# Modulation products in four column groups, attention scores two units ahead, and three extra products a unit, in a two-layer diffusion trunk

## The chip, the cores and the metric

The kernel runs on one core of one Trainium2 chip. The metric is the device time of one execution in microseconds. The core has five engines with an instruction queue each: TensorE (PE, with its weight loads shown apart as PEld), VectorE (DVE), ScalarE (ACT), GpSimd (POOL) and SyncE (SP, which here only issues transfers). They meet through semaphores alone.

## The reference

Two layers, each with a token mixer and an expert layer (PEER), over 640 tokens of width 1024: 128 context tokens (tile 0) and 512 latent tokens (tiles 1 to 4). The parts that the change touches are these two:

```python
mod = (jax.nn.silu(c) @ w_mod[l] + b_mod[l])[:, None, :]      # and the same with c_ctx: two rows of 6 x 1024
sh1, sc1, g1, sh2, sc2, g2 = jnp.split(mod, 6, axis=-1)
h = layer_norm(x) * (1.0 + sc1) + sh1
...
s = jnp.einsum('bqhmd,bkhmd->bhmqk', qb, k).astype(jnp.float32) * scale   # differential attention, 4 heads x 2 maps
a = jax.nn.softmax(s, axis=-1)
w = (a[:, :, 0] - lam * a[:, :, 1]).astype(v.dtype)
return jnp.einsum('bhqk,bkhd->bqhd', w, v)
...
s = jnp.einsum('bqhgd,bkhd->bhgqk', qb, k).astype(jnp.float32) * scale    # grouped-query attention, 8 heads
a = jax.nn.softmax(s, axis=-1).astype(v.dtype)
return jnp.einsum('bhgqk,bkhd->bqhgd', a, v)
```

A latent tile attends to 640 keys (512 latent, 128 cached), the context tile to its own 128.

## The kernel before

Each engine's program is written out by hand, in order, and runs that order; only the semaphores tie them. `Fori(0, LAYERS)` runs the layer twice. All weights come through `ring`, four slots of 128x2048 floats (1 MB each), which SP loads one after the other; a slot is loaded again when the last product that reads it is done.

**Modulation.** `w_mod` takes 24 slots a layer, of 256 output columns each: 8 at the start of the layer (`MOD1`) and 16 in the attention (`MOD2`), four for each latent tile. `modulation` (L545) multiplies the two condition vectors `cnds` (2 columns of weights on PE) with a slot, as a group of eight products over the 1024 inputs, whose sum stands on two partitions of PSUM. After four slots ACT copies the two rows of 1024 to `mrow` (`mod_rows`, L980), and `mod_columns` (L549) turns them into columns with 16 small matmul records.

**Attention.** `attend(t, nk)` stands in each engine's program and works through eight units of a tile: units 0 to 3 are the heads of the differential attention with two maps each, units 4 to 7 are two heads each of the grouped-query attention. For a unit u:

- PE `scores(u)` (L695): the two maps' scores, in banks 0 to 2 for even u and 3 to 5 for odd u;
- DVE `maxima(u)` (L1451, L1453): the maximum of each row and from it the bias of the exponential;
- ACT `exps(u)` (L1098): two exponentials of 640 columns with their sums, into `prob`;
- DVE `weights_of(u)`: the reciprocal of the sums, and for u below 4 the combination of both maps in `wd` (L1461 to L1469); for u from 4 the reciprocal alone (L1459);
- PE `turn_probs(u, m)` (L533): five transposes of 128x128, into bank 6 and, for the fifth, bank 0 or 3 (map 0), or into two banks of the unit's own scores (map 1, u from 4 alone);
- ACT `probs_out(u, m)` (L1110, L1111): the transposed probabilities to `pT` in SBUF, four and then the fifth;
- PE `values(u)` (L529): five or ten products with V, into bank 7;
- DVE `outputs(u)` (L1475, L1479): the result to `oall`.

In the trace one float32 product on PE is two records, and a transpose is one. A tile begins with ACT's copy `qcur` (L1089), which waits for the last `values` of the tile before. Latent tiles also have the modulation of four slots behind `scores(0)`. The order before is, on PE, `scores(u+1)`, `turn_probs(u)`, `values(u-1)`; on DVE `weights_of(u)`, `maxima(u+1)`, `outputs(u-1)`; on ACT `probs_out(u)`, `exps(u+1)`.

## Time and profile before

| | us |
|---|---|
| three runs, median (lowest, highest) | 5257.39 (5252.84 to 5262.58) |
| the profiled execution, its own time | 5252.15 |
| its span, first to last instruction | 5250.0 |
| one latent tile of the attention, eight of them | 65.4 to 66.0 |
| the context tile of the attention, two of them | 24.3 |

The span holds the layer twice. Each layer spends some 290 us in the attention, and more than half of its time in the expert layer, which the change leaves as it is. A record of PE in the rows has a length that reaches beyond the start of the next one, since products are pipelined; how long a stream takes is read from its start and the start of what follows.

### The profile page before, as it was taken

The numbers are of one execution on the slowest core, as the hardware profiler recorded it, in microseconds if no ns is written. First come the engines' busy times: TensorE is split into PE (matmuls) and PEld (weight loads), VectorE is DVE, ScalarE is ACT, GpSimd is POOL, SyncE is SP. The second block draws the span as 40 slices with busy tenths as digits, with TensorE's granted clock in tenths as the row PEclk, the third lists the DMA queues.
The fourth block names the chain that finished last, engine by engine and source line by source line (L and its number), as shares of the span: only waits on it lengthen the run. The fifth ranks groups of instructions, "written<-read, shape, count | busy, mean of one in ns | idle before, by whom it ended". The sixth has DMA issues, their size and how long they took to land.

```text
span 5250.0 us, 66283 instructions
## 1 busy us (share of the span) xinstructions
PE 4261.5 (81%) x23486; PEld 3636.6 (69%) x23486; DVE 3611.4 (69%) x6242; ACT 1406.2 (27%) x1999; POOL 1879.5 (36%) x1075
## 2 busy tenths in 40 slices
PE   7988799723479999999889888997144899999996
PEld 5955588613369888988778556885133798889885
DVE  2323313779979999999951333236999799999998
ACT  3233311211233332332232333111122333233331
POOL 2200000000058777887621000000000787778774
PEclk9988899867789999999989888998577899999998
DMA  4111111202289999999831211112023999999996
GB/s 172 62 56 64 68 67 71 73 24 72 64 294 408 397 366 370 405 399 361 326 132 62 81 64 52 72 65 71 10 83 86 349 404 384 369 375 408 391 369 239
DMA packets 326674, 1074.36 MB, mean 205 GB/s; under 512 B 25344, under 2 KB 123696, under 8 KB 275824
## 3 DMA queue, kind: packets, MB, share of 16 engines
q0 software_dynamic: 151168, 552.73, 27.6%
q1 hardware_dynamic: 75536, 464.03, 22.7%
q10 hardware_dynamic: 99808, 55.58, 3.6%
q8 instruction: 86, 1.41, 0.1%
q14 instruction: 76, 0.62, 0.0%
HBM read 1012.72 MB, written 59.51 MB: 204 GB/s over the span
## 4 chain that ended last, share of the span: by engine, by line
DVE 38%; PE 32%; DVEq 8%; issue 8%; POOL 8%; ACT 3%; DMA 2%; ACTq 0%; SPq 0%
PE PS L529 14%; DVE acc L1734 9%; POOL got L504 8%; DVE ring_lo L1708 6%; DVEq L1735 5%; PE PS L538 5%; PE PS L539 5%; PE PS L540 5%; DVE got L1731 5%; DVE ohB L1684 3%; PE PS L533 2%; DVE wtmp L1715 2%; DMA got<-u_rows,sidx 1%; ACT hT L975 1%; ACT prob L1098 1%
## 5 line engine op out<-in xcount | busy, mean ns | idle before, releaser
L504 POOL DMA_INDIRECT got<-u_rows,sidx x512 | 883.0, 1725 | 1980.8 <-ACT hT_hi L1247 1797.8
L504 POOL DMA_INDIRECT got<-v_rows,sidx x512 | 876.6, 1712 | 282.8 <-DVE acc L1734 188.6
L1253 ACT CAST ring_hi<-ring 128x2048 fp32r<-128x2048 f32 x256 | 489.3, 1913 | 1234.0 <-DMA ring<-weights 1227.0
L538 PE MATMUL PS<-hT_hi,ring_hi 128*128 128x384 f32 x2048 | 687.8, 336 | 55.1 <-DVE ring_lo L1708 55.1
L540 PE MATMUL PS<-hT_hi,ring_lo 128*128 128x384 f32 x2048 | 687.8, 336 | 0.0
L539 PE MATMUL PS<-hT_lo,ring_hi 128*128 128x384 f32 x2048 | 686.9, 335 | 0.0
L1734 DVE SCALAR_TENSOR_TENSOR acc<-got,weight,acc 128x1024 f32<-128x1024 f32 x512 | 657.6, 1284 | 37.1 <-issue 13.2
L538 PE MATMUL PS<-ring_hi,W_hi 128*128 128x512 f32 x1536 | 611.0, 398 | 87.8 <-DVE W_lo L1721 87.8
L1731 DVE SCALAR_TENSOR_TENSOR got<-got,hT 128x1024 f32<-128x1024 f32 x512 | 604.4, 1219 | 25.0 <-issue 19.2
L1708 DVE TENSOR_TENSOR ring_lo<-ring,ring_hi 128x2048 fp32r<-128x2048 f32 x256 | 586.8, 2293 | 29.8 <-issue 29.3
L539 PE MATMUL PS<-ring_lo,W_hi 128*128 128x512 f32 x1536 | 605.8, 394 | 0.0
L540 PE MATMUL PS<-ring_hi,W_lo 128*128 128x512 f32 x1536 | 605.4, 394 | 0.0
L538 PEld LDWEIGHTS PS<-hT_hi,ring_hi 128*128 128x128 f32 x2048 | 386.2, 189 | 60.4 <-DVE ring_lo L1708 55.5
L538 PEld LDWEIGHTS PS<-ring_hi,W_hi 128*128 128x128 f32 x1536 | 292.1, 190 | 163.5 <-DVE W_lo L1721 90.9
L539 PEld LDWEIGHTS PS<-hT_lo,ring_hi 128*128 128x128 f32 x2048 | 386.0, 188 | 4.8
L540 PEld LDWEIGHTS PS<-hT_hi,ring_lo 128*128 128x128 f32 x2048 | 385.8, 188 | 0.0
L533 PE MATMUL PS<-const,idx 128*128 128x128 f32 x18 | 5.4, 439 | 424.7 <-DVE idx L1664 424.7
L540 PEld LDWEIGHTS PS<-ring_hi,W_lo 128*128 128x128 f32 x1536 | 292.4, 190 | 62.4
L539 PEld LDWEIGHTS PS<-ring_lo,W_hi 128*128 128x128 f32 x1536 | 292.5, 190 | 58.3
L533 PEld LDWEIGHTS PS<-const,idx 128*128 128x128 f32 x18 | 3.0, 212 | 426.0 <-DVE idx L1664 426.0
L877 PE MATMUL PS<-ohB,ohA 128*128 128x128 f32 x1536 | 223.9, 290 | 90.9 <-DVE ohB L1684 90.9
L877 PEld LDWEIGHTS PS<-ohB,ohA 128*128 128x128 f32 x1536 | 188.5, 194 | 126.6 <-DVE ohB L1684 126.0
(250 smaller groups left out, 7819.0 us busy)
## 6 DMA issues: line engine op xcount, KB each, us to landing
ring<-weights SPq DMA_DIRECT2D x392, 1024.0 KB
gate_matrix<-stg ACTq DMA_DIRECT2D x12, 4096.0 KB, 15.9
G<-gate_matrix SPq DMA_DIRECT2D x128, 384.0 KB
got<-u_rows,sidx POOLq DMA_INDIRECT x512
got<-v_rows,sidx POOLq DMA_INDIRECT x512
x_wait<-x POOLq DMA_DIRECT2D x2, 2560.0 KB, 24.1
x_mix<-x_wait ACTq DMA_DIRECT2D x2, 2560.0 KB, 9.4
lnr<-lnrows POOLq DMA_DIRECT2D x4, 1024.0 KB, 4.7
```

The costliest lines, as they stand in the source:

```text
L504: pool.indirect_dma_start(out=got[:, n % GB, :], out_offset=None, in_=u_rows[:, :] if phase % 2 == 0 else v_rows[:, :], in_offset=bass.Ind ...
L529: last = mm(out, a, b, start=(n == 0), stop=(n == len(pairs) - 1))
L538: mm(out, a_hi, b_hi, start=first, stop=False)
L539: mm(out, a_hi, b_lo, start=False, stop=False)
L540: return mm(out, a_lo, b_hi, start=False, stop=final)
L877: last = mm(bank(4 + u, k * P, k * P + P), ohA[:, u, k, :], ohB[:, u % 2, k, :], start=True, stop=True)
L1253: nc.scalar.copy(ring_hi[:, s, :], ring[:, s, :]).then_inc(hi_ready, 1)
L1684: last = ts_(ohB[:, u % 2, k, :], iota, idxT[:, 1, token], idxT[:, 2, token], ALU.is_equal, ALU.mult)
L1708: tt(ring_lo[:, s, :], ring[:, s, :], ring_hi[:, s, :].bitcast(F32), ALU.subtract).then_inc(split_ready, 1)
L1731: stt(b3, b3, 1.0, hs, ALU.mult, ALU.mult, accum_out=pick16[:, c:c + 1]).then_inc(got_used, 1)
L1734: stt(acc[:, s, :], buf, weight16[:, c:c + 1], acc[:, s, :], ALU.mult, ALU.add).then_inc(got_used, 1)
L1735: dve.drain()
```

## The change

The modulation's products go to four groups of 32 columns of PE: chunk c of the inputs to group c % 4, whose sum stands on PSUM partitions 32g to 32g+31. `cnds` is padded with zeros to 32 columns, ACT copies all 128 partitions to `mrow`, and `mod_columns` adds the four groups by a product with `sel`, a constant that has ones at rows 32g and 32g+1. In the attention PE does scores two units ahead, DVE does `maxima(u+1)` before `weights_of(u)`, ACT does `exps(u+1)` before `probs_out(u)`. The fifth transpose of map 0 goes to bank 7 and is copied first, with a semaphore of its own, `fifth_ready`, on which `values` waits, because it writes bank 7 too. `keep_warm` puts three float32r products of 512 columns into bank 6 ahead of the transposes of units 1 to 7, in latent tiles; nothing reads them. `otmp` is moved to make room.

```diff
-        cnds, o = at("cnds", [KC, 2], o)
+        cnds, o = at("cnds", [KC, 32], o)
...
-            return (bank(6), bank(b, 0, P)) if m == 0 else (bank(b + 2), bank(b + 1, 0, P))
+            return (bank(6), bank(7, 0, P)) if m == 0 else (bank(b + 2), bank(b + 1, 0, P))
...
-                    group(out, [(cnds[:, c, :], w[:, c, :]) for c in range(KC)]).then_inc(mod_full, 1)
+                    for c in range(KC):
+                        g = c % 4
+                        last = mm(out[32 * g:32 * g + 32, :], cnds[:, c, :], w[:, c, :], start=(c < 4), stop=(c >= 4))
+                    last.then_inc(mod_full, 1)
...
-                        last = mm(out[:, 2 * k:2 * k + 2], mrow[0:2, k * P:k * P + P], ident[0:2, 0:2],
+                        last = mm(out[:, 2 * k:2 * k + 2], mrow[:, k * P:k * P + P], const[:, C_SEL:C_SEL + 2],
...
-                    modulation(MOD1 + k, PS[0:2, 256 * k:256 * k + 256])
+                    modulation(MOD1 + k, PS[:, 256 * k:256 * k + 256])
...
+                def keep_warm(out):
+
+                    for _ in range(WARM):
+                        mm(out, h_hi[:, 0, 0:P], h_hi[:, 0, 0:512], start=True, stop=True)
+
...
-                            pe.wait_ge(pT_ready, base_t + turn_group(u - 2, 0 if u < 6 else 1) + 1)
+                            if u >= 6:
+                                pe.wait_ge(pT_ready, base_t + turn_group(u - 2, 1) + 1)
...
                         if m == 0:
-                            pe.wait_ge(w_ready, base + u + 1)
                             if u >= 1:
                                 pe.wait_ge(pT_ready, base_t + turn_group(u, 0))
+                                if nk == 5:
+                                    keep_warm(bank(6))
+                            pe.wait_ge(w_ready, base + u + 1)
...
+                        if nk == 5:
+                            pe.wait_ge(fifth_ready, (l * (NT - 1) + t - 1) * UNITS + min(u + 2, UNITS))
...
+                    scores(1)
                     for u in range(UNITS):
-                        if u + 1 < UNITS:
-                            scores(u + 1)
+                        if u < 4:
+                            scores(u + 2)
                         for m in range(1 if u < 4 else 2):
                             turn_probs(u, m)
                         if u >= 1:
                             values(u - 1)
+                        if 4 <= u < UNITS - 2:
+                            scores(u + 2)
...
-                    nc.scalar.copy(mrow[0:2, :], src).then_inc(mrow_ready, 1)
+                    nc.scalar.copy(mrow[:, :], src).then_inc(mrow_ready, 1)
...
-                            nc.scalar.copy(pT[:, u % 2, m, 0:4, :].rearrange("p k n -> p (k n)"), four)
-                            nc.scalar.copy(pT[:, u % 2, m, 4, :], fifth).then_inc(pT_ready, 1)
+                            last = nc.scalar.copy(pT[:, u % 2, m, 4, :], fifth)
+                            if m == 0:
+                                last.then_inc(fifth_ready, 1)
+                            nc.scalar.copy(pT[:, u % 2, m, 0:4, :].rearrange("p k n -> p (k n)"), four).then_inc(pT_ready, 1)
...
                     for u in range(UNITS):
+                        if u + 1 < UNITS:
+                            exps(u + 1)
                         for m in range(1 if u < 4 else 2):
                             probs_out(u, m)
-                        if u + 1 < UNITS:
-                            exps(u + 1)
...
                     for u in range(UNITS):
-                        weights_of(u)
                         if u + 1 < UNITS:
                             maxima(u + 1)
+                        weights_of(u)
                         if u >= 1:
                             outputs(u - 1)
```

On DVE, in a latent tile, the stretch from the combination of unit 1 to that of unit 2. `smx` and `nbias` are `maxima`, `rinv` to `wd` are `weights_of`, `oall` is `outputs`. Before:

```order
L1469 SCALAR_TENSOR_TENSOR wd<-prob,rinv 128x640
L1448 REGISTER_ALU
L1451 TENSOR_REDUCE smx<-PS 128x2 [waits s_full]
L1453 TENSOR_SCALAR nbias<-smx 128x2
L1475 ISA [waits o_full]
L1475 COPY oall<-PS 128x128
L1461 RECIPROCAL rinv<-rsum 128x2 [waits p_ready]
L1463 TENSOR_TENSOR rneg<-rinv,lamw 128x1
L1465 TENSOR_SCALAR prob<-prob,rneg 128x640
L1468 ISA
L1469 SCALAR_TENSOR_TENSOR wd<-prob,rinv 128x640 [waits t_full]
```

And now:

```order
L1492 SCALAR_TENSOR_TENSOR wd<-prob,rinv 128x640
L1498 ISA [waits o_full]
L1498 COPY oall<-PS 128x128
L1471 REGISTER_ALU
L1474 TENSOR_REDUCE smx<-PS 128x2 [waits s_full]
L1476 TENSOR_SCALAR nbias<-smx 128x2
L1484 RECIPROCAL rinv<-rsum 128x2 [waits p_ready]
L1486 TENSOR_TENSOR rneg<-rinv,lamw 128x1
L1488 TENSOR_SCALAR prob<-prob,rneg 128x640
L1491 ISA
L1492 SCALAR_TENSOR_TENSOR wd<-prob,rinv 128x640 [waits t_full]
```

The maximum stood between the combination and the wait for `o_full`; now that wait follows the combination directly, and the maximum stands behind it.

On PE, in a latent tile, the step of unit 5. The `kT,qcur` rows are scores (of unit 6 before, of unit 7 now), `const,prob` are the transposes of unit 5, `V,pT` the values of unit 4, and `h_hi` in the second block the extra products. Before:

```order
L682 REGISTER_ALU [waits p_ready]
L695 MATMUL PS<-kT,qcur 128x128 [waits pT_ready]
L695 MATMUL PS<-kT,qcur 128x512
L695 MATMUL PS<-kT,qcur 128x256
L694 REGISTER_ALU
L695 MATMUL PS<-kT,qcur 128x384 [waits tail_full]
L703 REGISTER_ALU
L533 MATMUL PS<-const,prob 128x128 [waits pT_ready,w_ready]
L533 MATMUL PS<-const,prob 128x128 x9
L529 MATMUL PS<-V,pT 128x64 [waits o_ready,pT_ready]
L529 MATMUL PS<-V,pT 128x64 x9
```

And now:

```order
L681 MATMUL PS<-h_hi 128x512 [waits pT_ready]
L681 MATMUL PS<-h_hi 128x512 x2
L719 REGISTER_ALU
L536 MATMUL PS<-const,prob 128x128 [waits w_ready]
L536 MATMUL PS<-const,prob 128x128 x9
L532 MATMUL PS<-V,pT 128x64 [waits fifth_ready,o_ready,pT_ready]
L532 MATMUL PS<-V,pT 128x64 x9
L694 REGISTER_ALU [waits p_ready]
L707 MATMUL PS<-kT,qcur 128x128 [waits pT_ready]
L707 MATMUL PS<-kT,qcur 128x512
L707 MATMUL PS<-kT,qcur 128x256
```

The scores moved from ahead of the transposes to behind the values, and are those of one unit further on; the values wait for the fifth copy of their own step's transposes too.

On ACT, at the same step, two exponentials (`prob`) and the copies of two maps (`pT`). Before:

```order
L1110 COPY pT<-PS 128x512 [waits o_full,t_full]
L1111 COPY pT<-PS 128x128
L1103 REGISTER_ALU
L1110 COPY pT<-PS 128x512 [waits t_full]
L1111 COPY pT<-PS 128x128
L1092 REGISTER_ALU
L1098 ACTIVATE prob,rsum<-PS,nbias 128x640 [waits t_full,mx_ready]
L1098 ACTIVATE prob,rsum<-PS,nbias 128x640
```

And now:

```order
L1118 ACTIVATE prob,rsum<-PS,nbias 128x640 [waits t_full,mx_ready]
L1118 ACTIVATE prob,rsum<-PS,nbias 128x640
L1123 REGISTER_ALU
L1130 COPY pT<-PS 128x128 [waits o_full,t_full]
L1133 COPY pT<-PS 128x512
L1123 REGISTER_ALU
L1130 COPY pT<-PS 128x128 [waits t_full]
L1133 COPY pT<-PS 128x512
```

The exponentials of the next unit now stand ahead of the copies of this one, and of each map the fifth block is copied first.

## Rows read from the trace of the kernel before

**Rows 1.** Sums by stretch: us, busy (records) of PE, PEld, DVE, ACT, POOL; clock, DMA, GB/s

```profile
301.60:325.90 24.30, 14.78 (x68) 11.08 (x68) 11.46 (x47) 11.10 (x47) 0.00 (x0) 0.55 0.12 49
457.00:522.70 65.70, 55.09 (x324) 37.54 (x324) 23.39 (x51) 23.51 (x59) 0.00 (x0) 0.87 0.18 64
```

**Rows 2.** PE, one latent tile: start, us, line, operation, records [idle before <-released by]

```profile
458.07 2.51 PE L695 MATMUL PS<-kT,qcur 64*128 64x128 f32 x8 [1.45 <-ACT qcur L1089]
460.51 15.80 PE L529 MATMUL PS<-ring,cnds 128*2 128x256 f32 x64
477.49 1.94 PE L552 MATMUL PS<-const,mrow 2*128 2x2 f32 x16 [1.18 <-ACT mrow L984]
479.36 1.45 PE L695 MATMUL PS<-kT,qcur 64*128 64x128 f32 x8
481.75 1.33 PE L533 MATMUL PS<-const,wd 128*128 128x128 f32 x5 [0.93 <-DVE wd L1469]
...
488.62 2.34 PE L529 MATMUL PS<-V,pT 128*128 128x128 f32 x10
...
498.94 0.77 PE L533 MATMUL PS<-const,wd 128*128 128x128 f32 x5 [2.17 <-DVE wd L1469]
499.54 1.28 PE L529 MATMUL PS<-V,pT 128*128 128x128 f32 x10
...
502.48 1.31 PE L533 MATMUL PS<-const,prob 128*128 128x128 f32 x10 [0.28 <-DVE rinv L1459]
...
507.65 2.34 PE L529 MATMUL PS<-V,pT 128*128 128x64 f32 x20
...
515.62 1.31 PE L533 MATMUL PS<-const,prob 128*128 128x128 f32 x10 [0.83 <-DVE rinv L1459]
```

**Rows 3.** DVE in order of time, unit 3 of that tile

```profile
493.36 1.48 DVE L1451 TENSOR_REDUCE smx<-PS 128x2 f32<-128x1280 f32 x1
494.92 0.17 DVE L1453 TENSOR_SCALAR nbias<-smx 128x2 f32<-128x2 f32 x1
...
496.82 0.17 DVE L1461 RECIPROCAL rinv<-rsum 128x2 f32<-128x2 f32 x1 [1.00 <-ACT prob L1098]
...
498.80 1.49 DVE L1451 TENSOR_REDUCE smx<-PS 128x2 f32<-128x1280 f32 x1
...
500.96 0.29 DVE L1475 COPY oall<-PS 128x128 f32 x1 [0.43 <-PE PS L529]
```

**Rows 4.** ACT in order of time, around unit 4, and the next tile's start

```profile
500.22 0.27 ACT L1111 COPY pT<-PS 128x128 f32<-128x128 f32 x1
500.56 0.79 ACT L1098 ACTIVATE prob<-PS,nbias 128x640 f32<-128x640 f32 x1
...
502.02 0.20 ACT L1098 ACTIVATION_READ_ACCUMULATOR prob<-PS,nbias 128x1 f32 x1
...
522.65 1.04 ACT L1089 COPY qcur<-qT 128x1024 f32 x1 [4.82 <-PE PS L529]
```

**Rows 5.** Stretches of that tile, PE alone: us, busy (records), granted clock, DMA, GB/s

```profile
460.50:464.20 3.70, 3.70 (x11) 0.50 0.00 0
...
481.30:491.50 10.20, 7.84 (x33) 0.50 0.00 0
491.50:522.70 31.20, 25.69 (x199) 0.99 0.00 0
```

**Rows 6.** PE, last slot of the first modulation, layer 0

```profile
47.99 3.62 PE L529 MATMUL PS<-ring,cnds 128*2 128x256 f32 x16 [0.72 <-DMA ring<-weights]
```

**Rows 7.** DVE and ACT behind the first modulation, layer 1

```profile
2656.84 0.17 DVE L1335 TENSOR_SCALAR var<-mv 128x5 f32<-128x5 f32 x1
...
2658.35 0.21 ACT L964 ACTIVATE std<-var 128x5 f32<-128x5 f32 x1
```

**Rows 8.** PE in the expert layer, two float32r products of 512 columns in a row

```profile
2611.47 0.39 PE L538 MATMUL PS<-ring_hi,W_hi 128*128 128x512 f32 x1
...
2611.70 0.39 PE L539 MATMUL PS<-ring_lo,W_hi 128*128 128x512 f32 x1
```

More of the change, by code:

```diff
@@ L74 @@
 TURN_GROUPS = 12
+WARM = 3
 N_T = NT * TURN_GROUPS
@@ L96 @@
 N_GATHER = PHASES * P
-C_ID, C_IOTA, C_COS, C_SIN, C_NSIN, C_ROPEC, C_ROPES, C_ONE, C_LAM, C_BASE = 0, 128, 256, 384, 512, 640, 768, 896, 1024, 1028
-NCONST = 1030
+C_ID, C_IOTA, C_COS, C_SIN, C_NSIN, C_ROPEC, C_ROPES, C_ONE, C_LAM, C_BASE, C_SEL = 0, 128, 256, 384, 512, 640, 768, 896, 1024, 1028, 1030
+NCONST = 1032
 def layer_at(l, per_layer, n):
@@ L193, in trunk @@
         mtmp, t = at("mtmp", [T], t)
-        otmp, t = at("otmp", [2, 256], t)
         oall, _ = at("oall", [NT, D], z_at)
@@ L200, in trunk @@
         lnr, t = at("lnr", [2, D], t)
+        otmp, t = at("otmp", [2, 256], t)
         assert t <= f_at
@@ L274, in trunk @@
         kv_stored = sem("kv_stored")
+        cond_clear = sem("cond_clear")
         cond_ready = sem("cond_ready")
@@ L305, in trunk @@
         t_full = sem("t_full")
+        fifth_ready = sem("fifth_ready")
         pT_ready = sem("pT_ready")
@@ L729, in attend @@
                         for k in range(4):
-                            modulation(MOD2 + k, PS[0:2, 1536 + 256 * k:1792 + 256 * k], t - 1)
+                            modulation(MOD2 + k, PS[:, 1536 + 256 * k:1792 + 256 * k], t - 1)
                         mod_columns(l * N_COL + t + 2, bank(6, 0, 16))
+                    scores(1)
                     for u in range(UNITS):
-                        if u + 1 < UNITS:
-                            scores(u + 1)
+                        if u < 4:
+                            scores(u + 2)
                         for m in range(1 if u < 4 else 2):
@@ L955, in _ @@
             act.wait_ge(setup, 48)
-            A(cnds[:, :, :], cnd[:, :, :], ACT.Silu).then_inc(cond_ready, 1)
+            act.wait_ge(cond_clear, 1)
+            A(cnds[:, :, 0:2], cnd[:, :, :], ACT.Silu).then_inc(cond_ready, 1)
             used = lamw[:, 11:12]
@@ L983, in mod_rows @@
                         act.wait_ge(col_full, n)
-                    nc.scalar.copy(mrow[0:2, :], src).then_inc(mrow_ready, 1)
+                    nc.scalar.copy(mrow[:, :], src).then_inc(mrow_ready, 1)
                 for n in range(2):
-                    mod_rows(layer_at(l, N_MOD, 4 * n + 4), layer_at(l, N_COL, n) if n else None, PS[0:2, 1024 * n:1024 * n + 1024])
+                    mod_rows(layer_at(l, N_MOD, 4 * n + 4), layer_at(l, N_COL, n) if n else None, PS[:, 1024 * n:1024 * n + 1024])
                 root(0, NT)
@@ L1109, in probs_out @@
                         else:
-                            nc.scalar.copy(pT[:, u % 2, m, 0:4, :].rearrange("p k n -> p (k n)"), four)
-                            nc.scalar.copy(pT[:, u % 2, m, 4, :], fifth).then_inc(pT_ready, 1)
+                            last = nc.scalar.copy(pT[:, u % 2, m, 4, :], fifth)
+                            if m == 0:
+                                last.then_inc(fifth_ready, 1)
+                            nc.scalar.copy(pT[:, u % 2, m, 0:4, :].rearrange("p k n -> p (k n)"), four).then_inc(pT_ready, 1)
                     exps(0)
                     if nk == 5:
-                        mod_rows(l * N_MOD + 8 + t * 4, l * N_COL + t + 1, PS[0:2, 1536:2560])
+                        mod_rows(l * N_MOD + 8 + t * 4, l * N_COL + t + 1, PS[:, 1536:2560])
                     for u in range(UNITS):
+                        if u + 1 < UNITS:
+                            exps(u + 1)
                         for m in range(1 if u < 4 else 2):
                             probs_out(u, m)
-                        if u + 1 < UNITS:
-                            exps(u + 1)
                     act.wait_ge(o_full, base + UNITS)
@@ L1308, in _ @@
             reduce = nc.vector.tensor_reduce
+            nc.vector.memset(cnds[:, :, :], 0.0).then_inc(cond_clear, 1)
             dve.wait_ge(setup, 48)
@@ L1824, in constants @@
     base = [layer * EXPERTS for layer in range(LAYERS)]
+    sel = np.eye(32)[:, 0:2]
     parts = [np.eye(P), np.tile(n, (P, 1)), cos, sin, -sin, rc, rs, np.ones((P, P)), np.tile(lam, (P, 1)),
-             np.tile(base, (P, 1))]
+             np.tile(base, (P, 1)), np.tile(sel, (4, 1))]
     table = np.concatenate(parts, 1).astype(np.float32)
```

## The prediction

> **What bounds the attention now.** I read the sums by stretch first. A latent tile takes 65.7 us, in which PE is busy 55.1, DVE 23.4 and ACT 23.5, at a clock of 0.87; the context tile takes 24.3 at 0.55 [rows 1]. There are eight latent tiles (65.4 to 66.0 us) and two context tiles. PE looks like the bound, so I went on to PE in order of time [rows 2]. The tile starts at 456.98 with the copy of q (the one before the row at 522.65 in [rows 4], a tile of 65.67 us earlier), scores 0 follow at 458.07, and then 15.8 us belong to the modulation, 64 records without a gap. After 1.2 us of waiting for ACT's copy come the small products (477.49), scores 1 (479.36), and at 481.75 the transposes of unit 0. From there to those of unit 7 (515.62) it is 33.87 us, and 7.03 more to the tile's end.
>
> Within the units two things bound it. Up to unit 3 PE waits: 2.17 us ahead of the transposes at 498.94, for DVE's combination. DVE's own rows show why [rows 3]: the maximum begins at 493.36 and the bias ends at 495.09; then DVE waits for ACT's exponentials until 496.82; the combination ends at 498.9, and the next maximum begins. The step is 5.44 us: 1.73 (maximum and bias), 1.73 (the exponentials, [rows 4]: 500.56 to 502.22 is 1.66, and the handing over), 1.98 (from the reciprocal to the next maximum). PE's transposes and values lie under it. From unit 5 PE is the bound: transposes, 20 records of values in 2.34 us and scores of 1.45 follow each other, a step of 4.4 us (502.48 to 515.62 is three of them, 13.14).
>
> **The modulation.** A slot is 16 records in 3.62 us with its tail, at full clock [rows 6]; without the tail 3.45, or 0.216 a record. In four groups the records of different groups may run at once. Bounds: all four at once gives 3.45 / 4 = 0.87 a slot; the fastest steady stream of small float32 products that the tile shows, 20 records in 2.34 [rows 2] (at 507.65), is 0.117 a record and gives 1.87. Nearest is a stream that already runs in parts of the array: scores 1 takes 1.45 for 8 records of 64 input rows [rows 2], whose two maps stand in different halves of the rows. Its 2560 columns, at the modulation's 0.216 for 256, would take 2.16 in series; it has an efficiency of 2.16 / 1.45 / 2 = 0.75 of two at once. With that share of four, 0.87 / 0.75 = 1.16; I take 1.3.
>
> The Trainium skill (TensorE: Matmul & The Clock Gate, Measured speedup vs the span model) gives 3.07 times for four row tiles and 2.38 times for three column tiles. By the first a slot would be an estimated 1.12 us here, by its ratio for columns about the same; no run here shows four column groups yet. The Trainium skill (TensorEngine Tiling, Key Properties) also says that a change of tiling mode drains PE, which speaks against the change. It names no time; were a drain the tail of a stream, 3.62 - 3.45 = 0.17 [rows 6], into the groups and out of them, an estimated 0.34 a tile would be added, 3 us in all. No row here separates such a drain.
>
> In a tile the modulation starts at half clock, until 464.2 [rows 5]. Counted from the copy of q at 456.98: scores 0 end at 3.5; 3.7 us at half clock do 1.85 of the 5.2 us of products, and the rest takes 3.35: end at 10.55. ACT's copy and the handing over, as now, 1.15; the small products 1.94: 13.65. Scores 1, between 1.45 and 2.51 [rows 2]: 15.65. Now DVE's order counts: maximum 1 (1.7) stands ahead of combination 0 (2.0), where before the combination ran beside scores 1. The transposes of unit 0 begin at 19.4, before at 24.8: **5.4 us earlier**. With no half clock behind scores 0 it would be 17.0.
>
> **The order of the units.** Each step is followed from one transposes' start to the next, at full clock, from [rows 2] to [rows 4].
>
> - Unit 0 to 1: maximum 2 (1.7), combination 1 (2.0): 3.7. No output stands between them yet.
> - Unit 1 to 2, 2 to 3: DVE has put the wait for `values(u-1)` between combination and maximum, and `values(u-1)` now stands behind the transposes of u and the copy of their fifth block. So transposes 0.77, fifth copy with the handing over 0.35, values 1.28, output with the wait for it 0.3, maximum and bias 1.7, combination 2.0: 6.4 each. What was hidden under maximum and exponentials lies bare, against a saving of the exponentials alone.
> - 3 to 4: the same without the combination, which is a reciprocal: 4.6.
> - 4 to 5: ACT does the exponentials of unit 5 ahead of the copies of unit 4, so the fifth copy comes 1.9 us after the transposes' start, not 1.1; then values 3 (1.28), and only then scores 6 (1.45), maximum 6 (1.72), reciprocal: 6.5.
> - 5 to 6: the same with values of 2.34: 7.5.
> - 6 to 7: no scores are left: 1.9, values 2.34, output 0.5, reciprocal: 4.85. The end, as now, 7.0.
>
> That is 3.7 + 12.8 + 4.6 + 6.5 + 7.5 + 4.85 = 39.95 against 33.87: **6.1 us later**. Scores two units ahead give nothing for units 6 and 7, since there they are behind the values. The three extra products are 0.227 us each [rows 8], 0.68 a unit; they lie ahead of the wait for DVE, which is longer than that at each step (some 1.2 to 2 us), so I cost them at nothing. Without that cover they would cost 0.68 x 7 x 8 = 38 us, and at half clock they are 1.3 each unit and can delay the transposes.
>
> **The sum.** A latent tile: -5.4 + 6.1 = +0.7, eight times +6. The clock: PE's work is now on the path of every unit, so a stretch at half clock, which before cost little up to unit 3, costs in full: transposes 0.77 to 1.33, values 1.28 to 2.34 [rows 2], 1.6 a unit, and some 3.5 in a step from unit 4. Before, one such stretch of 10.2 us [rows 5] follows the small products. I expect it shorter now, as scores 1 and 2 stand back to back and the extra products fill, but allow 0.5 us a tile for one: +4. Context tiles: the same order, with shorter operations; the steps from unit 4 lose, the first gains, +1.5 each: +3. The first modulation: in layer 0 PE waits for the slot's transfer [rows 6], so only its own 3.6 us behind the last slot shorten, and PE, idle in between, may then be at half clock: -1. In layer 1 what follows waits for DVE's variance (2657.01) and ACT's table load that the late copy holds up until 2658.35 [rows 7]: -1.3. Together 6 + 4 + 3 - 2.3 = **+10.7 us** on 5252.15, 5262.9. The profiled execution is 5.2 below the median of the runs, so I predict a median of **5268 us**.
>
> **The rivals.**
> 1. *Faster: the groups run fully at once and the clock stays up.* Scores 1 and 2 back to back and the extra products speak for the clock; the two stretches at half clock in this tile against [rows 5]. At 0.87 a slot the modulation is 3.5 us, 1.85 of it in the 3.7 us at half clock, and ends at 8.85; with scores 1 of 1.45 unit 0 starts at 17.1, 2.3 earlier than in the forecast, and the 0.5 is gone: 2.8 a tile, 22 in all, 5246; without the half clock at the start 1.85 less again, 5231. It decides from where unit 0's transposes begin less than 18.7 us into a tile with the steps above: then a latent tile is shorter than now.
> 2. *The clock is the bound.* The new order has 1.2 to 2 us of idle time on PE in each unit. If PE falls to half clock in the middle of the units once more, for some 10 us as now, that is two steps at +1.6 to +3.5, 5 us a tile: +40, 5308. Against it: from 491.5 on in this tile the clock is 0.99, with idle times of up to 2.17 us [rows 2, 5].
> 3. *Groups side by side only as fast as the stream of small products*, 1.87 a slot: 2.3 a tile, +18: 5286.
> 4. *The groups do not run at once at all*, 3.45 a slot: 8.6 a tile, +69: 5337. The row halves of the scores speak against it.
>
> **How the numbers follow.** My forecast (gain and loss nearly cancel; its own range 5244 to 5284) 0.40; rival 1 0.28; rival 2 0.16; rival 3 0.12; rival 4 0.04. A measurement of this kernel can tell about 0.2%, 10.5 us, from no change: 5247 to 5268. Of the forecast 0.05 lies below that, 0.19 within and 0.16 above, since it stands at the upper edge; of rival 1 0.23 below and 0.05 within; the others above. Faster 0.28, same 0.24, slower 0.48. The range 5228 to 5310 leaves out rival 4 and the far ends of 1 and 2.
>
> **What would show it.** Modulation: 64 records of 32 weight columns in 6 to 8 us a tile, half clock at its start included, and the small products at about 11.7 us. Order: on DVE an idle time ahead of `oall`, ended by PE, of some 2 us in units 1 and 2 and of 3 from unit 4, in place of that ahead of `rinv`, ended by ACT; steps of 6.4 and 7.5. The extra products followed by idle time that DVE ends. I am wrong if the steps of units 1 to 3 stay under 5.8, if a slot takes less than 1 us, or if the clock in latent tiles leaves 0.8 to 0.95.

## The result, and the profile after

| | us |
|---|---|
| before, six runs beside the changed kernel, median (lowest, highest) | 5256.52 (5252.84 to 5262.58) |
| changed, six runs | 5276.40 (5271.51 to 5279.59) |
| ratio, with its 95% interval | 1.0037 (1.0024 to 1.005) |
| profiled execution of the changed kernel, its span | 5276.72, 5274.6 |

The changed kernel is slower by 0.4%, 19.9 us where 10.7 were forecast. The sums by stretch, for the context tile, the first latent tile of layer 0 and the third (the columns are those of [rows 1]):

```profile
302.30:327.90 25.60, 14.85 (x68) 11.12 (x68) 10.84 (x47) 11.15 (x47) 0.00 (x0) 0.56 0.11 47
327.90:397.60 69.70, 55.91 (x345) 41.15 (x345) 23.18 (x51) 23.68 (x59) 0.00 (x0) 0.82 0.16 61
463.70:529.00 65.30, 49.59 (x345) 35.98 (x345) 23.04 (x51) 23.66 (x58) 0.00 (x0) 0.92 0.15 64
```

The third tile takes 65.3 us against 65.7 in [rows 1], though PE is busy for 5.5 us less: what the modulation gave up stands now as idle time in the units. The first tile takes 4.2 us more than before (65.4), at a clock of 0.82. PE in order of time, in the third tile, which begins at 463.7:

```profile
467.22 4.50 PE L551 MATMUL PS<-ring,cnds 128*32 128x256 f32 x64
472.95 1.95 PE L558 MATMUL PS<-const,mrow 128*128 128x2 f32 x16 [1.23 <-ACT mrow L1004]
474.82 3.93 PE L707 MATMUL PS<-kT,qcur 64*128 64x128 f32 x16
480.34 0.77 PE L536 MATMUL PS<-const,wd 128*128 128x128 f32 x5 [1.58 <-DVE wd L1492]
...
490.61 0.77 PE L536 MATMUL PS<-const,wd 128*128 128x128 f32 x5 [1.90 <-DVE wd L1492]
491.82 1.35 PE L532 MATMUL PS<-V,pT 128*128 128x128 f32 x10 [0.45 <-ACT pT L1130]
493.10 1.45 PE L707 MATMUL PS<-kT,qcur 64*128 64x128 f32 x8
494.48 0.97 PE L681 MATMUL PS<-h_hi 128*128 128x512 f32 x3
497.27 0.76 PE L536 MATMUL PS<-const,wd 128*128 128x128 f32 x5 [1.82 <-DVE wd L1492]
...
508.53 1.31 PE L536 MATMUL PS<-const,prob 128*128 128x128 f32 x10 [1.00 <-DVE rinv L1482]
510.41 2.42 PE L532 MATMUL PS<-V,pT 128*128 128x64 f32 x20 [0.56 <-ACT pT L1130]
512.76 1.45 PE L707 MATMUL PS<-kT,qcur 64*128 64x128 f32 x8
514.14 0.97 PE L681 MATMUL PS<-h_hi 128*128 128x512 f32 x3
516.10 1.31 PE L536 MATMUL PS<-const,prob 128*128 128x128 f32 x10 [1.00 <-DVE rinv L1482]
```

Against [rows 2] the modulation takes 4.5 us in place of 15.8, and the transposes of unit 0 start 16.7 us into the tile in place of 24.8. The first step is shorter (3.5 for 5.8), each one behind it longer: 490.61 to 497.27 is 6.7, where before it was 5.4, and 508.53 to 516.10 is 7.6. DVE's rows of the same unit say what it waits for:

```profile
493.32 0.29 DVE L1498 COPY oall<-PS 128x128 f32 x1 [2.76 <-PE PS L532]
493.52 1.48 DVE L1474 TENSOR_REDUCE smx<-PS 128x2 f32<-128x1280 f32 x1
495.08 0.17 DVE L1476 TENSOR_SCALAR nbias<-smx 128x2 f32<-128x2 f32 x1
495.16 0.16 DVE L1484 RECIPROCAL rinv<-rsum 128x2 f32<-128x2 f32 x1
...
496.33 0.89 DVE L1492 SCALAR_TENSOR_TENSOR wd<-prob,rinv 128x640 f32<-128x640 f32 x1
```

In [rows 3] the wait of this unit was 1.00 us, ahead of `rinv`, ended by ACT. Now it is 2.76 us, ahead of `oall`, ended by PE; the scores that the maximum reads were ready before this wait began (PE's scores at 486.37), but the maximum stands behind it. The exponentials follow the bias with no wait left ahead of `rinv`.

### The profile page after: what moved, and what is told of

The parts are those of the page before. It is cut to its first block, busy times and chain, and to the rows that moved or that the text cites. A ratio compares the mean times of both kernels' runs of the same rounds, so it can differ in the third digit from the quotient of the medians.

```text
span 5274.6 us, 66567 instructions
## 1 busy us (share of the span) xinstructions
PE 4219.6 (80%) x23654; PEld 3640.2 (69%) x23654; DVE 3607.1 (68%) x6243; ACT 1407.9 (27%) x1999; POOL 1891.6 (36%) x1075
## 4 chain that ended last, share of the span: by engine, by line
PE 35%; DVE 34%; DVEq 9%; POOL 9%; issue 8%; ACT 3%; DMA 2%; ACTq 0%; SPq 0%
PE PS L532 11%; DVE acc L1757 9%; POOL got L507 9%; PE PS L541 6%; PE PS L542 6%; PE PS L543 6%; DVEq L1758 5%; DVE ring_lo L1731 5%; DVE ohB L1707 3%; DVE got L1754 2%; PE PS L536 1%; PE PS L707 1%; DVE wtmp L1738 1%; ACT hT L995 1%; DVEq L1475 1%
## 5 line engine op out<-in xcount | busy, mean ns | idle before, releaser
L541 PE MATMUL PS<-hT_hi,ring_hi 128*128 128x384 f32 x2048 | 687.8, 336 | 55.1 <-DVE ring_lo L1731 55.1
L1474 DVE TENSOR_REDUCE smx<-PS 128x2 f32<-128x1280 f32 (+1 forms) x80 | 101.8, 1273 | 255.6 <-PE PS L707 255.6
```

Of the source, the lines that this page charges most:

```text
L541: mm(out, a_hi, b_hi, start=first, stop=False)
```

## The experiments

One latent tile of layer 0 stands for each kernel, the second for e1, e3 and e5, the third for the others: where unit 0's transposes start, the seven steps between the transposes of units 0 to 7, the tile's length and its granted clock, read from the traces; and the median time of the kernel with its ratio to the runs of before made beside it. Tiles of one run differ with the clock: the first three of a layer take 65.3 to 69.7 us in the changed kernel, 75.6 to 81.0 in e4, 55.6 to 57.4 in e7, 52.1 to 55.1 in e9, 53.1 to 58.4 in e11. The runs of before beside them have medians of 5250.7 to 5258.5, so a difference of two kernels that were not run side by side (the changed one; e1, e2, e4, e5; e3, e6, e7, e8; e9, e10, e11) is safe to some us only.

```
kernel                unit 0  steps                          tile   clock  median   ratio (95% interval)
before                 24.8   5.8 6.0 5.4 3.5 4.0 4.8 4.3    65.7   0.87   5256.5
changed                16.7   3.5 6.7 6.7 4.8 6.5 7.6 5.1    65.3   0.92   5276.4   1.0037 (1.0024-1.0050)
e1 groups only         13.2   5.8 5.9 5.4 3.5 4.0 4.8 4.3    55.1   0.84   5180.8   0.9860 (0.9843-0.9876)
e5 e1 + extra          14.0   6.0 5.3 5.4 4.0 4.5 5.5 4.2    57.3   0.86   5190.9   0.9879 (0.9863-0.9896)
e4 order, one group    27.0   3.5 6.7 6.7 4.8 6.5 7.6 5.0    75.6   0.93   5362.2   1.0208 (1.0191-1.0225)
e2 no extra            16.7   3.7 8.5 7.8 6.4 7.5 7.6 6.7    77.1   0.68   5346.8   1.0176 (1.0159-1.0193)
e3 old DVE order       14.1   5.5 8.4 7.1 5.5 8.5 9.0 6.0    71.2   0.88   5310.2   1.0101 (1.0083-1.0119)
e6 max two ahead       16.7   4.2 5.0 5.0 3.1 5.8 7.6 5.0    61.4   0.86   5228.1   0.9947 (0.9930-0.9963)
e7 mixed order         13.2   7.6 6.3 5.1 3.1 3.9 4.9 4.4    55.6   0.87   5188.5   0.9865 (0.9848-0.9881)
e8 e7 + extra          13.7   7.5 5.1 5.0 3.1 4.7 5.7 4.3    56.2   0.89   5193.8   0.9879 (0.9862-0.9895)
e9 late outputs        14.2   5.4 3.9 4.1 3.1 3.9 4.9 4.4    53.6   0.88   5158.3   0.9823 (0.9807-0.9839)
e10 e9 + at start      12.6   5.7 4.4 4.1 3.1 3.9 4.9 4.4    52.9   0.89   5150.5   0.9809 (0.9792-0.9825)
e11 e1 + at start      12.8   5.4 5.5 5.8 3.5 4.0 4.8 4.3    55.0   0.90   5180.3   0.9861 (0.9844-0.9878)
```

**e1, the groups alone.** Scores, transposes, values, maxima, exponentials, copies and the fifth block's bank stand as before, and there are no extra products; the groups stay.

```diff
                     for u in range(UNITS):
-                        if u < 4:
-                            scores(u + 2)
+                        if u + 1 < UNITS:
+                            scores(u + 1)
...
-                        if u + 1 < UNITS:
-                            maxima(u + 1)
                         weights_of(u)
+                        if u + 1 < UNITS:
+                            maxima(u + 1)
```

> The modulation in four groups as in the changed kernel, the attention in the order of the kernel before, without extra products. My theory (the groups gain 11 us a latent tile and the new order gives them back): the 64 records take about 4.5 us in place of 15.8, so unit 0's transposes start at about 13.5 us into a tile in place of 24.8, and the units take 33.9 us as before: latent tiles of 54 to 56 us, eight times -10 to -11, a time of about 5165 to 5180 us. Rival (the clock): the modulation was what brought PE to full clock, and without its 16 us of products the units run at half clock for longer; the steps from unit 4, where PE is the bound, then cost up to 3.5 us more each, the tiles take 60 to 63 us and the time is 5210 to 5235. Second rival (the tile is bound by something else, such as the four slots of weights a tile): tiles stay at 65 us and the time at 5255.

PE and the sum of one tile:

```profile
382.10 4.19 PE L551 MATMUL PS<-ring,cnds 128*32 128x256 f32 x64
```

```profile
378.60:433.70 55.10, 44.56 (x324) 34.49 (x324) 23.48 (x51) 23.55 (x59) 0.00 (x0) 0.84 0.19 76
```

5180.8: the whole gain of the groups, 10.5 us a tile, stands, and the steps are those of before. Both rivals fall. One half of the change is thus worth -74 us (against 5254.8, the runs of before beside it), and the other half gives it all back.

**e5, the same with the extra products.**

```diff
-                            pe.wait_ge(w_ready, base + u + 1)
                             if u >= 1:
                                 pe.wait_ge(pT_ready, base_t + turn_group(u, 0))
+                                if nk == 5:
+                                    keep_warm(bank(6))
+                            pe.wait_ge(w_ready, base + u + 1)
```

> As the kernel with the groups alone, with the three extra products a unit put ahead of the wait for DVE's weights in units 1 to 7 of a latent tile; the order of the units is that of the kernel before. If the extra products bring the clock up and lie under the wait for DVE in units 1 to 3 (2.2 us), but are bare in units 4 to 7, where that wait is 0.3 to 0.8 us: up to 4 x 0.5 = 2 us a tile more than without them, +16 us. Rival (clock): where the kernel with the groups alone shows half clock in the units, they win it back, and this kernel is the faster by 10 to 30 us.

+10 us, where up to 16 were expected. From unit 3 on they are bare in the steps (4.0, 4.5 and 5.5 for 3.5, 4.0 and 4.8), where the wait for DVE is shorter than they last. The two stretches of attention are 9.9 and 9.8 us longer than e1's, 20 in all; outside them this trace is 8 us shorter than e1's, within what e12 below shows to be chance.

**e4, the order alone.**

```diff
-                    for c in range(KC):
-                        g = c % 4
-                        last = mm(out[32 * g:32 * g + 32, :], cnds[:, c, :], w[:, c, :], start=(c < 4), stop=(c >= 4))
-                    last.then_inc(mod_full, 1)
+                    group(out, [(cnds[:, c, 0:2], w[:, c, :]) for c in range(KC)]).then_inc(mod_full, 1)
```

> The modulation as one group on two partitions as in the kernel before, with the attention's new order and the extra products. My theory: the 64 records take 15.8 us in place of 4.5, all else as in the changed kernel: latent tiles of 66 + 11 = 77 us, a time of 5276 + 90 = 5366; and against the kernel before +110, which is the price of the new order (steps +6 a tile) and of scores 1 and 2 and maximum 1 ahead of unit 0 (+4 to +5 a tile) and of the context tiles (+3). Rival (the order costs little by itself, and the loss comes from the clock that a short modulation leaves behind): tiles of 69 to 71 us, a time of 5290 to 5310.

5362.2, within 4 us of it: order and extra products cost 107 us, and the groups are worth 86 in this order, 74 in the old one. Its longest latent tile is the third of layer 1 (81.0 us at a clock of 0.82).

**e2, without the extra products.**

```diff
-WARM = 3
+WARM = 0
```

> The changed kernel without the three extra products a unit. In its trace they lie ahead of idle times of 0.5 to 1.9 us in units 1 to 6, which DVE ends, and are bare only in unit 7. My theory (they cost nothing and hold nothing that matters): -0.7 us a tile, -5 us, about 5271. Rival (they hold the clock): without them the latent tiles, whose units run at full clock now, show half clock between unit 1 and unit 5; at 1.6 us for each unit up to 3 and 3.5 from unit 4 a stretch of 10 us costs 5 us a tile, +40 us: about 5316.

5346.8: the rival is right, and more so than it said: 70 us. PE in two units of one tile, and the sums of the tile and of a stretch in it:

```profile
508.50 2.47 PE L532 MATMUL PS<-V,pT 128*128 128x128 f32 x10 [0.45 <-ACT pT L1130]
510.90 1.76 PE L707 MATMUL PS<-kT,qcur 64*128 64x128 f32 x8
515.16 1.30 PE L536 MATMUL PS<-const,wd 128*128 128x128 f32 x5 [2.50 <-DVE wd L1492]
516.91 2.47 PE L532 MATMUL PS<-V,pT 128*128 128x128 f32 x10 [0.45 <-ACT pT L1130]
```

```profile
478.40:555.50 77.10, 58.25 (x324) 46.17 (x324) 23.13 (x51) 23.77 (x59) 0.00 (x0) 0.68 0.14 54
...
515.10:525.30 10.20, 7.49 (x33) 6.86 (x34) 1.92 (x4) 3.81 (x10) 0.00 (x0) 0.50 0.00 0
```

The values take 2.47 in place of 1.35, and they stand in the chain of every unit, as the prediction had it of a stretch at half clock. The new order without its extra products costs 166 us (5346.8 against e1's 5180.8); with them 96.

**e3, DVE's order put back** in the changed kernel:

```diff
                     for u in range(UNITS):
+                        weights_of(u)
                         if u + 1 < UNITS:
                             maxima(u + 1)
-                        weights_of(u)
```

> The changed kernel with DVE's order put back: the weights of unit u, then the maximum of u+1, then the outputs. My theory (the loss is the wait for the values that DVE has between combination and maximum) says that steps 1 to 2 and 2 to 3 fall from 6.7 to the 5.4 of DVE and ACT in turn, since the wait for the values now lies under ACT's exponentials, that step 0 to 1 rises from 3.5 to 5.4 and unit 0 starts 1.5 us earlier; from unit 4 ACT's exponentials of the next unit, which stand ahead of its copies, then come after a later maximum, so that steps 5 to 6 and 6 to 7 rise to 8.4 and 6.8. Together a tile of 64 to 65 us, a time of 5262 to 5276: DVE's order alone doesn't repair it. Rival (ACT's order, not DVE's, is what costs): steps 1 to 2 and 2 to 3 stay at 6.4 to 6.7 and the time is 5276 or above.

Missed by both theories: 5310.2, slower than the changed kernel. PE's rows show the wait that I had forgotten up to unit 3:

```profile
426.72 1.35 PE L532 MATMUL PS<-V,pT 128*128 128x128 f32 x10 [2.56 <-ACT pT L1130]
...
434.11 1.35 PE L532 MATMUL PS<-V,pT 128*128 128x128 f32 x10 [2.82 <-ACT pT L1130]
```

The values wait 2.6 to 2.8 us for the fifth copy, which ACT does behind the exponentials of the next unit; these now wait for a maximum behind the combination. ACT's order needs DVE's: with DVE's put back alone it is worse. No run puts back ACT's order alone.

**e6, the maximum two ahead.** On DVE alone:

```diff
+                    maxima(1)
                     for u in range(UNITS):
-                        if u + 1 < UNITS:
-                            maxima(u + 1)
                         weights_of(u)
+                        if u < 4:
+                            maxima(u + 2)
                         if u >= 1:
                             outputs(u - 1)
+                        if 4 <= u < UNITS - 2:
+                            maxima(u + 2)
```

> The changed kernel with one thing moved: on DVE the maximum of unit u+2 stands directly behind the weights of u and ahead of the outputs of u-1, for u below 4; all else as changed. My theory (the wait for the values stands ahead of the maximum and holds up the chain) says that the maximum no longer waits for it, so that steps 1 to 2 and 2 to 3 fall from 6.7 to about 5.0, which is then PE's own row of transposes 0.8, wait for the fifth copy 0.45, values 1.35, scores 1.45 and extra products 0.96; step 3 to 4 falls from 4.8 to 4.0; the steps from 4 on stay. -4 us a tile, eight times -32, context tiles -2: about 5242. Rival (the wait for the fifth copy and PE's order set the step, wherever the maximum stands): the steps stay at 6.4 or more, and the time at 5276.

The steps are 5.0 as worked out, and the gain of 48 us is more than the 34 expected: step 4 to 5 fell too, 6.5 to 5.8, and the first latent tiles of the layers, 69.7 and 69.0 us in the changed kernel, take 61.3 and 61.5 here, like the others. DVE in that order:

```profile
469.52 1.48 DVE L1474 TENSOR_REDUCE smx<-PS 128x2 f32<-128x1280 f32 x1
...
472.37 0.29 DVE L1498 COPY oall<-PS 128x128 f32 x1 [1.12 <-PE PS L532]
472.58 0.15 DVE L1484 RECIPROCAL rinv<-rsum 128x2 f32<-128x2 f32 x1
```

The wait for the values is 1.12 us, not 2.76: the maximum fills the rest. This one place was half of the 96 us that order and extra products cost (5276.4 against e1's 5180.8).

**e7 and e8, a mixed order**: up to unit 4 two ahead, from unit 5 as before, e7 without the extra products. On PE, and likewise on DVE and ACT:

```diff
                     for u in range(UNITS):
-                        if u < 4:
-                            scores(u + 2)
+                        if 1 <= u < 4:
+                            scores(u + 2)
+                        elif 5 <= u < UNITS - 1:
+                            scores(u + 1)
                         for m in range(1 if u < 4 else 2):
                             turn_probs(u, m)
+                        if u == 0:
+                            scores(2)
                         if u >= 1:
                             values(u - 1)
-                        if 4 <= u < UNITS - 2:
-                            scores(u + 2)
```

> The modulation in four groups and no extra products; up to unit 4 scores and maximum two units ahead of the weights, with the outputs behind the maximum; from unit 5 on PE, DVE and ACT in the order of the kernel before; unit 0's weights ahead of maximum 1 and its transposes ahead of scores 2. My theory (order before costs 5.4 us a step, as maximum, exponentials and combination follow each other; with the maximum done beside the exponentials the step is DVE's own 1.98 + 1.72 + 0.3 = 4.0): steps 5.5, 4.0, 4.0, 3.5 and then 4.0, 4.8, 4.3 as before, a tile 3.5 to 4 us shorter than with the groups alone, eight times: about 5150 against 5181. Rival (clock): with steps bound by DVE and 1 us of PE idle in each, PE falls to half clock in the units, as in the changed kernel without the extra products, where tiles took 74 to 77 us; then PE's own row of about 3.6 us a step becomes 6.5: a time of 5190 to 5230.

> As the kernel with the mixed order, with the three extra products ahead of the transposes of units 1 to 7 in latent tiles. If the clock is full without them they only cost: up to unit 3 PE's row is then 3.6 + 1.0 = 4.6 us against DVE's 4.0, +0.6 a step, and from unit 4, where PE is the bound, +0.5 to +0.7 a step: +3.5 us a tile, about 5180. If the clock falls without them they win: 10 to 50 us faster than the mixed order alone.

Missed: 5188.5, no better than e1. The steps were 5.1, not 4.0, since the output of `values(u-1)` still stood ahead of the next reciprocal; and step 0 to 1 was 7.6, since DVE's maximum 2 waits 2.24 us for scores 2 (it starts at 455.03), which e7 has behind the transposes of unit 0, in a stretch at a clock of 0.67 (451 to 459). The rival's half clock reaches into the next step (0.72 from 459 to 465, a step of 6.3 for 5.1), and from 465 the clock is 1.00; the time is a little below the rival's range. With the extra products (e8) it is 5 us more, within what the intervals leave open.

**e9, the outputs later**, and scores 2 ahead of unit 0's transposes again:

```diff
-                        if 1 <= u < 4:
+                        if u < 4:
                             scores(u + 2)
...
-                        if u == 0:
-                            scores(2)
...
                         if u >= 2:
+                            outputs(u - 2)
                             dve.wait_ge(t_full, base_t + u - 1)
                         stt(wd[:, b, 0:w], prob[:, b, 0, 0:w], rinv[:, u % 4, 0:1], prob[:, b, 1, 0:w],
...
+                        if u == 4:
+                            outputs(2)
...
-                        if u >= 1:
+                        if u >= 4:
                             outputs(u - 1)
```

> The mixed order (groups, no extra products) with one wait moved: DVE copies out the values of unit u-2 inside the weights of u, between the product of the second map and the combination, no longer ahead of the reciprocal; scores 2 stand ahead of the transposes of unit 0 again. In the mixed order the step of 5.1 was transposes 0.8, wait for the fifth copy 0.35, values 1.35, output 0.3, weights 2.0 with the handing over, a closed chain. My theory says that with the output behind the first half of the weights 1.1 of this lies beside the values: steps 1 to 2 and 2 to 3 of 4.1 in place of 5.1, step 3 to 4 as it was, step 0 to 1 of 5.7 in place of 7.6: 3 to 4 us a tile less than the mixed order, about 5160. Rival (the clock: where PE idles less it is no better, since half clock holds the scores and the first steps): a tile of 55 us, the time at 5180, no better than the groups alone.

```profile
457.02 0.55 DVE L1492 TENSOR_SCALAR prob<-prob,rneg 128x640 f32<-128x640 f32 x1
457.76 0.29 DVE L1503 COPY oall<-PS 128x128 f32 x1 [0.18 <-issue]
457.97 0.88 DVE L1497 SCALAR_TENSOR_TENSOR wd<-prob,rinv 128x640 f32<-128x640 f32 x1
458.82 1.49 DVE L1478 TENSOR_REDUCE smx<-PS 128x2 f32<-128x1280 f32 x1
```

5158.3, 30 us less than e7, or 22 if each is set against the runs of before beside it; the ratios lie apart either way. The step, 4.1 from one combination to the next (453.85 to 457.97), is DVE's own work but for 0.19 us that its maximum waits for PE's scores at 454.91. Step 0 to 1 fell from 7.6 to 5.4 with the other edit; the two were not tried apart.

**e10 and e11, extra products at the tile's start**, five ahead of scores 0 and five ahead of the small products, on e9 and on e1, none in the units:

```diff
+                    if nk == 5:
+                        keep_warm(bank(6))
                     pe.wait_ge(qcur_ready, l * NT + t + 1)
...
+                        keep_warm(bank(6))
                         mod_columns(l * N_COL + t + 2, bank(6, 0, 16))
```

> As the late outputs, with five extra products at two places of each latent tile in which PE waits for ACT: ahead of scores 0 (1.5 us for the copy of q) and ahead of the small products (1.2 us for the copy of the modulation's rows). They cost nothing at full clock (1.1 us) and up to 1 us each at half clock. My theory is that the half clock at a tile's start and in its first units follows the idle stretches around its end, and that these products shorten it: 1 to 3 us a tile, about 5145. Rival: the clock keeps its pattern and they cost up to 2 us a tile: about 5175.

> The groups alone in the order of the kernel before, with the five extra products at the same two places. The price of the half clock at a tile's start by itself: if they shorten it, tiles of 53 to 54 us in place of 55.2, about 5165; if not, 5181 to 5195.

e10 is the fastest of all at 5150.5; its first three latent tiles of a layer take 52.8 to 53.1 us where e9's take 52.1 to 55.1, but the ratios of the two overlap, so that gain is not shown. e11 gained nothing against e1: unit 0 comes 0.2 to 1.7 us earlier in six tiles and 0.2 to 0.3 later in two, and some of its tiles show longer half clock (58.4 us at 0.79). At the start itself the products do what they were put there for: the 64 records of the modulation take 3.66 us in all eight tiles of e10 and in six of e11, against 3.9 to 5.6 in e9. But half clock then comes later in the tile (0.73 from 470 to 481 in e10's third).

**e12, the kernel before once more**, with no edit.

> The kernel before once more, unchanged, for a second trace of it. Outside the two stretches of attention its first trace shows 4658.5 us, those of the eleven kernels measured so far and of the changed one 4663.4 to 4676.4, though only the first modulation differs there. If the 13 us that the changed kernel's trace has over it there are chance (the trace of before was its lowest run), this one shows 4662 to 4672 there at an attention of 591 to 592, a span of 5254 to 5264. If that part really is slower with the groups, it shows 4656 to 4661 again.

Its ratio to the runs of before is 1.0003 (0.9993 to 1.0013), its span 5256.4, with 294.7 and 294.9 us of attention (from the first copy of q to the copy of the gate) and 4666.8 outside. So 8 of the 13 us that the changed kernel's trace has over the first one outside the attention are chance; the other 5 lie within the spread of the kernels (4663.4 to 4676.4), and whether anything of them is the change's stays open.

## Why the prediction was right, and where it was off

**What bounds it, and which way it goes: right, and shown.** Gain and loss nearly cancel within a latent tile: +0.7 was forecast, -0.4 was measured in the third tile. e1 and e4 show both sides by themselves.

**The modulation: the term was mis-sized.** I took 1.3 us a slot, by the efficiency of the scores. The changed kernel's stretches of it:

```profile
467.20:468.90 1.70, 1.70 (x18) 0.79 (x20) 1.49 (x1) 0.00 (x0) 0.00 (x0) 0.50 0.00 0
469.00:471.70 2.70, 2.70 (x52) 1.27 (x44) 0.08 (x1) 1.66 (x4) 0.00 (x0) 1.00 0.28 100
```

Half clock holds until 468.97, and the 64 records end at 471.72: 1.75 / 2 + 2.75 = 3.62 us at full clock for what takes 4 x 3.45 + 0.17 = 13.97 in series. That is 3.9 times, 0.9 a slot, the lower bound. e10 shows it without that working: in its third tile the same 64 records start at 431.72 and take 3.66 us, at a clock of 1.00 throughout, 3.8 times. My sign of error ("if a slot takes less than 1 us") is thus met, and unit 0 starts at 16.7, 8.1 us earlier than before, not 5.4. The Trainium skill (TensorE: Matmul & The Clock Gate, Measured speedup vs the span model) has 3.07 for four row tiles; this row passes it. The drain that the Trainium skill (TensorEngine Tiling (Array Packing), Key Properties) sets on a change of tiling mode doesn't show: the groups start at 467.22, 2.44 us behind the scores' start at 464.78, as the one group did before (460.51 behind 458.07).

**The order of the units: right step by step.** Forecast 3.7, 6.4, 6.4, 4.6, 6.5, 7.5, 4.85; measured 3.5, 6.7, 6.7, 4.8, 6.5, 7.6, 5.1: 40.8 where 39.95 was said, and the end 7.8 for 7.0, where the last values ran into half clock. Why the steps are long was the wait for the values ahead of the maximum: shown by e6, which moves the maximum alone. The copies behind the exponentials are ACT's part: from unit 4 the values start 1.87 us behind their unit's transposes (503.90 behind 502.03), as forecast; e3 shows what that costs when the exponentials come late, and what it costs by itself no run shows. It took both, the larger gain of the modulation and these 1.7 us more, for the tile to come out so near; part of this agreement is luck.

**Rival 1** had its mark (unit 0 before 18.7) and its shorter tile, but by 0.4 us, not by the 1.6 that its figures give (7.7 earlier, 6.1 later), since the steps and the end took 1.7 back; and not every tile keeps the clock.

**The clock: right in kind, placed wrongly.** I allowed 0.5 us for each of eight tiles, 4 in all. It is the first latent tile of each layer that pays, 69.7 and 69.0 us against 65.4 and 65.6, 7.6 together; the second tiles take 0.5 us more than before. Why the first tile is the one stays open. The context tile ahead of it, at a clock of 0.56 and without extra products, is not enough for it: in e6 the context tiles have 0.55 and 0.56 and the first latent tiles are no longer than the others, and in e4 the longest is the third of layer 1.

**The extra products: cost right, worth missed.** Their cost is hidden in this order, as said: in units 1 to 6 an idle time of 0.49 to 1.9 us follows them, which DVE ends, and in unit 7 DVE's reciprocal ends at 521.09, where the transposes start at 521.15. But I allowed them only as part of the 0.5 us, and e2 shows that they hold 70 us; rival 2 describes, in kind, the kernel without them. My evidence against it, a clock of 0.99 from 491.5 on [rows 5], came from the order of before and did not hold for the new one without them.

**The context tiles** lost 1.3 and 1.4 us, +2.7 where +3 was forecast. **The first modulation** gained next to nothing, where -2.3 was forecast, and for another reason in each layer. Layer 0, the last slot and the small products behind it:

```profile
47.75 1.94 PE L551 MATMUL PS<-ring,cnds 128*32 128x256 f32 x16 [2.57 <-DMA ring<-weights]
49.61 3.58 PE L558 MATMUL PS<-const,mrow 128*128 128x2 f32 x16
```

And before, behind the slot of [rows 6]:

```profile
51.53 1.94 PE L552 MATMUL PS<-const,mrow 2*128 2x2 f32 x16
```

The small products come 1.9 us behind the slot's start in place of 3.5, and take 3.6 in place of 1.9: what the groups save in front of them, PE gives back in them. From the slot's start to the next transposes (57.72 now, 58.02 before) it is 10.0 us in both, and 9.2 in e12. The forecast names the reason, half clock behind idle PE, and underrates it. The lengths are those that layer 1 has at half clock; the clock column reads 1.00 over these rows of layer 0, which doesn't fit them, and that stays open.

Layer 1, last slot, small products, and the stretch before:

```profile
2651.50 1.94 PE L551 MATMUL PS<-ring,cnds 128*32 128x256 f32 x16 [1.60 <-DMA ring<-weights]
2653.36 3.58 PE L558 MATMUL PS<-const,mrow 128*128 128x2 f32 x16
```

```profile
2642.00:2653.00 11.00, 6.94 (x64) 2.30 (x64) 10.55 (x11) 2.50 (x3) 0.00 (x0) 0.56 1.01 419
```

The same stretch in the kernel before:

```profile
2642.00:2653.00 11.00, 11.00 (x53) 4.33 (x51) 6.26 (x9) 0.00 (x0) 3.03 (x5) 1.00 0.91 312
```

There PE was busy without a gap at full clock. Now a slot takes 1.94 us at half clock and then PE waits for the transfer. But this clock costs nothing here: the modulation takes 19.3 us where it took 29.7, and the transposes that follow it wait for DVE, now and before:

```profile
2669.14 3.25 PE L536 MATMUL PS<-const,xn 128*128 128x128 f32 x14 [7.53 <-DVE xn L1373]
```

```profile
2659.73 3.67 PE L533 MATMUL PS<-const,xn 128*128 128x128 f32 x16 [0.69 <-DVE xn L1350]
```

From DVE's first `x<-x,mixed` to that `xn` it is 34.2 us now, 34.5 in the first trace of before and 35.5 in e12's. ACT's `std`, for which DVE waited 1.58 us, now keeps it 0.28, as forecast; against the first trace most of that went into a longer idle time ahead of DVE's `stats` (5.66 us for 4.65).

**The ledger.** Against the first trace of before: attention +5.5 and +5.9 us, 11.4 against 13 forecast; outside it +13.2 against -2.3, of which e12 shows 8.3 to be chance. That trace was of an execution below the median of its runs, so the spans differ by 24.6 and the medians by 19.9. Against e12's trace the span differs by 18.2: 13.4 in the attention and 4.8 outside it, of which 0.6 lie ahead of layer 0's attention, 0.7 between the two and 3.5 behind layer 1's, where the change touches nothing. What makes these 3.5 no run shows. That the attention's loss has the size forecast is luck in part: of the 8.7 us that the latent tiles lost against the first trace, 7.6 are the two long first tiles, and the third tiles lost nothing, where 0.7 each was forecast.

## What to carry to other kernels

Before you reorder an engine that runs its program in order, look at what stands behind each of its waits: a wait for a late partner belongs behind all work that is already free to go, and here moving DVE's maximum, 1.5 us a unit, ahead of such a wait was worth 48 us. When a change has two halves, run each alone: here one half was worth -74 us and hid a loss of some 95. Put PE's fillers in by a measurement with and without them, in the order in which they are to stand: the same three products were worth 70 us in one order and cost 10 in another.

## What the runs showed of the hardware

Four column groups of PE with 32 columns of weights each ran 3.8 to 3.9 times as fast as one (64 records in 3.62 us at full clock by the changed kernel's rows, 3.66 in e10). In the changed order, 21 extra products a tile, some 0.96 us a unit, moved PE's granted clock from 0.68 to 0.92 in the tiles shown. And a modulation in groups, whose slots PE finishes before the next 1 MB has come, ran at a lower clock: over the last 11 us of layer 1's first modulation it was 0.53 to 0.83 in the eleven kernels with groups, and 1.00 in the three without (before, e12, e4).
